# A four-layer decoder step on one core: the opening reordered, three modulation units in each gap, and another order of transfers behind the convolution

### What is the reference?

```python
def rms_norm(x, g):
    return x * lax.rsqrt(jnp.mean(x * x, axis=-1, keepdims=True) + EPS) * g

def adaln(c, w, b):                      # w: (1024, 6144)
    mod = jax.nn.silu(c) @ w + b
    return jnp.split(mod[:, None, :], 6, axis=-1)

def modulate(x, g, shift, scale):
    return rms_norm(x, g) * (1 + scale) + shift

def conv_mixer(h, buf, w_in, k, w_out):  # layer 0; w_in: (1024, 3072)
    b_gate, c_gate, u = jnp.split(h @ w_in, 3, axis=-1)
    u_ext = jnp.concatenate([buf, c_gate * u], axis=1)
    return (b_gate * depthwise_conv3(u_ext, k)) @ w_out, u_ext[:, -2:]

for i in range(4):                       # for the prompt and for the samples
    sh1, sc1, g1, sh2, sc2, g2 = adaln(c, ada_w[i], ada_b[i])
    x = x + g1 * mixer[i](modulate(x, norm1_g[i], sh1, sc1))
    x = x + g2 * (jnp.square(jax.nn.relu(modulate(x, norm2_g[i], sh2, sc2) @ mlp_w1[i])) @ mlp_w2[i])
```

### What does the change do?

Opening: only the first columns of the tables (identity, ones, eps) are loaded ahead; the rest, the conv state and twelve of the sixteen small vector loads come behind the first exponential. The first eight modulation units are four through the ring and four through `side`; TensorE works the first ones between the transposes of x. The norm's reciprocal stands ahead of the modulation. Only the first unit of `conv_in` (not two) is worked chunk by chunk behind the norm. Gaps: three side units instead of four; two more of each layer stand in the MLP (behind units 7 and 23). In the split norms, half a weight unit's high part moves behind the root on ScalarE, and its low part from behind chunk 1 to behind chunk 4 on VectorE. Transfers: behind the convolution the MLP's first weight units are issued ahead of the last side units, which TensorE also takes up earlier; some side units are issued one unit earlier.

```diff
-NCH = {"ada": [0] * KD}
+ADA_MAIN = 4
+NCH = {"ada": [0] * ADA_MAIN}
-SIDE_LAYER0 = (SIDE_PARTS - 1) * KD
+SIDE_FIRST = KD - ADA_MAIN
+SIDE_LAYER0 = SIDE_FIRST + (SIDE_PARTS - 1) * KD
-GAP_SIDES = 4
+GAP_SIDES = 3
+SIDE_BEHIND = sorted([*range(0, 32, 2), 7, 23])
...
 SyncE
-            for k in range(KD):
-                load(k, k % RING, 1, SIDE_COLS, ada[0, ...], first=k < RING)
+            for k in range(ADA_MAIN):
+                load(k, k % RING, 1, SIDE_COLS, ada[0, ...], first=True)
+            for v in range(SIDE):
+                load_first(v)
...
-                if l + 1 < DEPTH:
+                if 0 < l and l + 1 < DEPTH:
                     for x in range(SIDE):
                         load_side(l + 1, x)
                 for u in range(16):
                     load(b1 + u, (b1 + u) % RING, KD, 256, w1[:, :, u * 256:(u + 1) * 256])
+                    if l == 0 and u < 3:
+                        for v in (((0, 15),), ((1, 0), (1, 1)), ((1, 2),))[u]:
+                            load_side(*v)
                     side_behind(l, u)
...
-                elif u >= RING and u % 2 == 0:
-                    load_side(l + 1, GAP_SIDES + u // 2)
-                if u in (29, 31):
-                    load_side(l + 1, SIDE_LAYER - GAP_SIDES + (u - 29) // 2)
+                if u - RING in SIDE_BEHIND:
+                    load_side(l + 1, GAP_SIDES + SIDE + SIDE_BEHIND.index(u - RING))
...
                 load(U, U % RING, KD, 256, conv_in[:, :, u * 256:(u + 1) * 256])
+                if u == 0:
+                    for v in range(SIDE, SIDE_FIRST):
+                        load_first(v)
...
                 load_side(0, 11 + u)
-            load_side(0, 15)
             mlp(0)
...
 ScalarE
             act.dma_start(c_in[1:1 + NS, :], A["c_sample"]).then_inc(sem("c_landed"), 16)
-            act.dma_start(cv_in[0:2 * NS, :], A["state_conv"]...).then_inc(sem("c_landed"), 16)
-            act.dma_start(tab[:, :], A["tables"]).then_inc(sem("tables_landed"), 16)
-            act.dma_start(pages_sb[:, :], ...).then_inc(sem("tables_landed"), 16)
-            act.dma_start(mask_in[:, :], A["masks"]).then_inc(sem("masks_landed"), 16)
+            act.dma_start(tab[:, 0:first_tab], A["tables"][:, 0:first_tab]).then_inc(sem("ident_landed"), 16)
...
+            act.wait_ge(sem("start_turned"), 1)
+            act.activation(c_exp[:, 0, :], bank[5][:, 0:KD * (1 + NS)], ACT.Exp, scale=-1.0)...
+            act.dma_start(cv_in[0:2 * NS, :], A["state_conv"]...).then_inc(sem("conv_state_landed"), 16)
...
-                weights_hi(phase, 1, words=first_words(phase, 1), halves=(1,))
...
+                if ni:
+                    norm_std(ni)
+                if second:
+                    weights_hi(second, 1, words=first_words(second, 1), halves=(1,))
                 act.wait_ge(sem("mod_ready"), SIDE_PARTS * l + (SIDE_PARTS if w else 1))
...
 TensorE
-            pe.wait_ge(sem("tables_landed"), 32)
-            pe.wait_ge(sem("c_landed"), 48)
+            pe.wait_ge(sem("ident_landed"), 16)
+            pe.wait_ge(sem("c_landed"), 32)
...
+            turn_x(0)
+            turn_x(1)
+            pe.wait_ge(sem("silu_ready"), 1)
+            for k in range(ADA_MAIN):
+                weights(k)
+                modulation(0, k, ring[:, k % RING, :]).then_inc(sem("unit_done"), 1)
+                turn_x(2 + k)
+            turn_x(KD - 2)
+            turn_x(KD - 1)
...
+            for v in range(SIDE):
+                first_side(v)
             pe.wait_ge(sem("x_copied"), KD)
             norm(0, split=True)
+            pe.wait_ge(sem("conv_state_landed"), 16)
+            pe.wait_ge(sem("late_vecs_landed"), 16 * LATE_VEC_DMAS)
...
+            for v in range(SIDE, SIDE_FIRST):
+                first_side(v)
...
-            pairs("conv_in", 12, KD, ni=0, each=lambda u: side_unit(0, u))
+            pairs("conv_in", 12, KD, ni=0, each=after_conv_in, first=1)
...
-                side_unit(0, 12 + u)
+                for x in ((12, 13), (14,), (15,), ())[u]:
+                    side_unit(0, x)
...
 VectorE, in the norm
-                for k in range(KD):
-                    prompt(k)
-                    if k == 1:
-                        if split:
-                            low(0)
-                        if second:
-                            weights_lo(second, 1, words=first_words(second, 1), halves=(1,))
-                        sample(slice(2, KD))
-                    if split and k >= 2:
-                        low(k - 1)
+                prompt(0)
+                prompt(1)
+                if split:
+                    low(0)
+                    low_sample(slice(0, 2)).then_inc(sem("h_split"), 1)
+                sample(slice(2, KD))
+                if split:
+                    low(1).then_inc(sem("h_split"), 1)
+                for k in range(2, KD):
+                    prompt(k)
+                    if split:
+                        if k == 2:
+                            dve.wait_ge(sem("h_hi"), KD * split_norm(ni) + 3)
+                            low_sample(slice(2, KD))
+                        low(k).then_inc(sem("h_split"), 1)
+                    if second and k == 4:
+                        weights_lo(second, 1, words=first_words(second, 1), halves=(1,))
...
 VectorE, in the opening
+            norm_root(0)
+            weights_lo("conv_in", 0)
             modulated(0)
-            weights_lo("conv_in", 0)
-            weights_lo("conv_in", 1)
             norm(0, split=True)
...
-            for u in range(2, 10):
+            for u in range(1, 10):
                 weights_lo("conv_in", u)
```

More of the change, by code:

```diff
@@ L84 @@
 SIDE_COLS = 6 * D // SIDE_PARTS
-SIDE_LAYER0 = (SIDE_PARTS - 1) * KD
+SIDE_FIRST = KD - ADA_MAIN
+SIDE_LAYER0 = SIDE_FIRST + (SIDE_PARTS - 1) * KD
 SIDE_LAYER = SIDE_PARTS * KD
-GAP_SIDES = 4
+GAP_SIDES = 3
 GAP_FIRST = 1
+SIDE_BEHIND = sorted([*range(0, 32, 2), 7, 23])
 FIRST_WORDS = {"mla_qa": (SLOT, KD * P)}
 TAB, _n = {}, 0
-for _name, _k in (("ident", P), ("ones", P), ("halves", P), ("swa_prompt0", G * P), ("swa_prompt1", G * TP), ("mla_new", NS * SS), ("causal", P), ("cos", T), ("sin", T), ("rot", ROPE),
-                  ("pool_rc", 4 * 16), ("eps", 1)):
+for _name, _k in (("ident", P), ("ones", P), ("eps", 1), ("halves", P), ("swa_prompt0", G * P), ("swa_prompt1", G * TP), ("mla_new", NS * SS), ("causal", P), ("cos", T), ("sin", T), ("rot", ROPE),
+                  ("pool_rc", 4 * 16)):
     TAB[_name] = slice(_n, _n + _k)
@@ L334, in build @@
         acc_free = [sem(f"acc_free{i}") for i in range(4)]
-        VEC_DMAS = 16
+        VEC_DMAS, LATE_VEC_DMAS = 4, 12
         stores = [0]
@@ L419, in _, with side_slot, load_first @@
             ada = A["ada_w"].rearrange("l (k p) n -> l k p n", p=P)
-            for k in range(KD):
-                load(k, k % RING, 1, SIDE_COLS, ada[0, k:k + 1, :, 0:SIDE_COLS].rearrange("k p n -> p k n"), first=k < RING)
+            for k in range(ADA_MAIN):
+                load(k, k % RING, 1, SIDE_COLS, ada[0, k:k + 1, :, 0:SIDE_COLS].rearrange("k p n -> p k n"), first=True)
+            def side_slot(v):
+                if v >= SIDE:
+                    sp.wait_ge(sem("side_done"), v - SIDE + 1)
+            def load_first(v):
+                side_slot(v)
+                sp.dma_start(side[:, v % SIDE, :], ada[0, ADA_MAIN + v, :, 0:SIDE_COLS]).then_inc(sem(f"side_landed{v % SIDE}"), 16)
+            for v in range(SIDE):
+                load_first(v)
             def load_side(l, x):
                 v = side_no(l, x)
-                if v >= SIDE:
-                    sp.wait_ge(sem("side_done"), v - SIDE + 1)
+                side_slot(v)
                 if l == 2 and x == 0:
@@ L432, in load_side, with plain @@
                   .then_inc(sem(f"side_landed{v % SIDE}"), 16)
-            def plain(phase, w, n, kc=KD, cols=256, col0=0, sides=None):
+            def plain(phase, w, n, kc=KD, cols=256, col0=0, sides=None, first=0):
                 v = w.rearrange("(k p) n -> p k n", p=P)
-                for u in range(n):
+                for u in range(first, n):
                     U = UNIT0[phase] + u
@@ L440, in plain @@
                     load(U, U % RING, kc, width, v[:, :, c:c + width])
-                    if sides and u in (1, 3):
+                    if sides and u in (0, 2):
                         load_side(sides, SIDE_LAYER - 2 + u // 2)
@@ L543, in _ @@
             plain("mla_qa", A["mla_w_qa"][0], 2, sides=3)
-            plain("mla_kva", A["mla_w_kva"][0], 2)
+            plain("mla_kva", A["mla_w_kva"][0], 1)
             load_side(3, SIDE_LAYER - 1)
+            plain("mla_kva", A["mla_w_kva"][0], 2, first=1)
             plain("mla_qb", A["mla_w_qb"][0], 4, kc=3, cols=384)
@@ L711, in last_squares, with norm_std, norm @@
                 squares(ni, (7,))
-                weights_hi(phase, 1, words=first_words(phase, 1), halves=(1,))
-            def norm(ni, split=False):
```

(105 more changed lines are left out.)

22 lines of the change are left out of this document (9 added, 13 removed).

### What does the profiler show before the change?

How to read it: one execution, slowest core, us unless ns; L and a number is a source line. 1 busy time by engine, 2 the same in 40 slices (tenths; PEclk the granted TensorE clock), 3 DMA queues, 4 the chain that set the end, 5 groups by cost and what they waited for, 6 DMA issues and landing times.

```text
span 2222.5 us, 33644 instructions
## 1 busy us (share of the span) xinstructions
PE 2011.6 (91%) x13396; PEld 1720.5 (77%) x13396; DVE 1146.5 (52%) x1942; ACT 813.9 (37%) x1605; POOL 31.4 (1%) x57
## 2 busy tenths in 40 slices
PE   4797899999998877999977999988789999889997
PEld 1684799979986554999965999863568888669997
DVE  1462754458834434654357554467735555356532
ACT  1420443335433323443224443232435445235422
POOL 0000000000010000000000000000000000000000
PEclk9899999999997999999998999997789999799999
DMA  6774665554450997565664665632007677434442
GB/s 233 262 264 150 227 212 209 192 206 133 130 169 5 266 272 249 185 209 193 231 217 151 210 209 199 225 107 88 0 24 256 209 247 245 161 113 145 148 148 79
DMA packets 229511, 398.82 MB, mean 179 GB/s; under 512 B 9288, under 2 KB 195567, under 8 KB 215793
## 3 DMA queue, kind: packets, MB, share of 16 engines
q1 hardware_dynamic: 224912, 332.69, 45.2%
q0 software_dynamic: 3296, 59.76, 8.1%
q10 hardware_dynamic: 1161, 4.34, 0.6%
HBM read 391.23 MB, written 59.76 MB: 203 GB/s over the span
## 4 chain that ended last, share of the span: by engine, by line
PE 81%; DVE 9%; DMA 3%; ACT 3%; issue 2%; ACTq 0%; SPq 0%; POOL 0%; DVEq 0%; POOLq 0%
PE bank L1164 38%; PE bank L1070 11%; PE bank L1592 8%; PE bank L1083 4%; PE bank L1035 3%; PE bank L1139 3%; PE bank L1251 2%; DVE rstd L1846 2%; PE bank L1392 1%; DMA work<-in_ada_w 1%; PE bank L1622 1%; PE bank L1129 1%; PE bank L1296 1%; PE bank L1344 1%; PE bank L1308 1%
## 5 line engine op out<-in xcount | busy, mean ns | idle before, releaser
L1713 DVE TENSOR_TENSOR ring_lo<-ring,ring_hi 128x1024 fp32r<-128x1024 f32 (+1 forms) x324 | 380.1, 1213 | 365.3 <-ACT ring_hi L695 365.2
L695 ACT ACTIVATE ring_hi<-ring 128x1024 fp32r<-128x1024 f32 (+1 forms) x324 | 323.1, 1046 | 333.8 <-PE bank L1164 279.6
L1164 PE MATMUL bank<-hidden_hi,ring_hi 128*128 128x320 f32 x1024 | 318.9, 311 | 0.0
L1164 PE MATMUL bank<-hidden_hi,ring_lo 128*128 128x320 f32 x1024 | 316.4, 309 | 0.0
L1164 PE MATMUL bank<-hidden_lo,ring_hi 128*128 128x320 f32 x1024 | 316.3, 309 | 0.0
L1164 PE MATMUL bank<-h_hi,ring_hi 128*128 128x320 f32 x896 | 279.6, 312 | 0.1
L1164 PE MATMUL bank<-h_lo,ring_hi 128*128 128x320 f32 x896 | 276.2, 308 | 0.0
L1164 PE MATMUL bank<-h_hi,ring_lo 128*128 128x320 f32 x896 | 275.9, 308 | 0.0
L1164 PEld LDWEIGHTS bank<-hidden_hi,ring_hi 128*128 128x128 f32 x1024 | 192.2, 188 | 20.1 <-issue 20.1
L1164 PEld LDWEIGHTS bank<-hidden_lo,ring_hi 128*128 128x128 f32 x1024 | 192.3, 188 | 0.0
L1164 PEld LDWEIGHTS bank<-hidden_hi,ring_lo 128*128 128x128 f32 x1024 | 192.2, 188 | 0.0
(11 more groups left out here) (281 smaller groups left out, 3334.4 us busy)
## 6 DMA issues: line engine op xcount, KB each, us to landing
ring<-in_mlp_w SPq DMA_DIRECT2D x128, 1024.0 KB, 5.4
work<-in_ada_w SPq DMA_DIRECT2D x88, 1024.0 KB, 7.5
ring<-in_swa_w_qkv SPq DMA_DIRECT2D x18, 1024.0 KB, 5.0
out_swa_s<-in_state_swa POOLq DMA_DIRECT2D x8, 2016.0 KB, 9.7
ring<-in_conv_w_in SPq DMA_DIRECT2D x12, 1024.0 KB, 5.9
work<-in_state_swa SPq DMA_DIRECT2D x48, 256.0 KB, 8.8
work<-in_cache_mla SPq DMA_DIRECT2D x64, 160.0 KB, 2.2
ring<-in_ada_w SPq DMA_DIRECT2D x8, 1024.0 KB, 11.9
```

The lines of the kernel that those rows point to most:

```text
L695: act.activation(ring_hi[:, place, part], ring[:, s, part], ACT.Copy).then_inc(sem("weights_hi"), 1)
L1164: mm = pe.matmul(bank[a % 4][:, 0:T], w[:, k, :], x(k), start=first and k == 0 and j == 0, stop=last and k == KD - 1 and j == 2)
L1713: dve.tensor_tensor(ring_lo[:, s, part], ring[:, s, part], ring_hi[:, place, part], ALU.subtract)\
```

### How fast was the old version?

| | |
|---|---|
| median of three runs | 2223.14 us (2217.63 to 2225.77) |
| the profiled execution: its time, its span | 2224.36 us, 2222.5 us |
| busy: PE, PEld, DVE, ACT | 2011.6 (91%), 1720.5 (77%), 1146.5 (52%), 813.9 (37%) us |
| mean granted TensorE clock | 0.944 |
| PE busy, 0 to 75 us, in stretches of 15 us | 0.00, 6.24, 11.72, 6.55, 6.89 us |
| granted clock in the same stretches | 1.00, 1.00, 1.00, 0.71, 0.61 |
| PE busy, 212 to 216, 216 to 220, 220 to 224, 224 to 228 us | 1.30, 0.00, 0.00, 2.15 us |
| granted clock in these | 1.00, 0.82, 0.50, 0.50 |
| DMA over the span | 398.82 MB, mean 179 GB/s |

### What happened to the run time?

The kernel now needs 1.2% less time.

The median falls from 2224.45 to 2196.55 us (four executions of each; 2217.63 to 2226.06 and 2188.67 to 2200.69): a ratio of 0.9876, interval 0.9857 to 0.9896, so 27.9 us or 1.2% faster. The forecast was 2177 us.

The account below looks back on a forecast made before the run. The prediction took TensorE to be bound by what feeds it, not by transfer rate. Gains of 28 us (opening), 13 (behind the convolution) and 6 (later gaps), together 47, took 2223 to 2176 us; predicted 2177, range 2160 to 2197.

Parts of the forecast that it names:

- first two mechanisms: Opening: loads overlap with norm and transposes, 28 us; behind the convolution: MLP's first weights there in time, 13 us.
- the third sum: Gaps of later layers: shorter norm chain and one unit less gain about 1 us in each of six, 6 us.
- The convolution's end: Behind the convolution: with the MLP's weights in time, the last residual update starts near 211.8, not 225.8 us; 13 us gained.
- The opening: Start of kernel: overlapping loads with norm and transposes brings the first split product from 68.1 to near 38 us; 28 us net.
- The 2 us behind it: After the first split product: about 2 us go back, since the second weight unit is no longer split ahead.
- The mis-sized term: Start of kernel: about 11.6 MB land before the first split product, 29 us at 400 GB/s plus 2 us of start.
- the 7 us: Before the first split product: some 7 us for the last modulation unit, its transposition and the first chunk.
- The rate of the transfers: Start of kernel: loads were taken to run at 400 GB/s, so transfers were not the floor.
- The later gaps: Gaps of later layers: norm chain 1.5 us shorter and one 1 us unit moved out; about 1 us each, 6 us.
- The way to a slower kernel: Three layers: two added side units hold up weight loads, 11 us each time, giving 2242 us; chance of slower 0.02.

### Why the gain was real but smaller than forecast

The outcome: 27.9 us faster, where 46 to 47 were forecast, from three sums: 28 us in the opening, 13 behind the convolution, 6 in the later gaps. The main cause of the gain is that weights and modulation units are now in place when TensorE wants them: the reordered opening is worth 22.7 us and the transfer order behind the convolution 11.7, and the change of the later gaps takes 5 to 8 us back. Direction and first two mechanisms were right, and the third sum had the wrong sign. The time, 2196.6 us, lies within 1 us of the upper end of the stated range (2160 to 2197): that it fell inside is luck as much as judgement.

**The convolution's end: right.** The step said that the MLP's first weights were issued only when the last side unit had freed its slot, and that issuing them earlier takes 13 us from the gap. With this order alone on the kernel before, the time fell by 11.7 us (2225.6 to 2213.9, ratio 0.9936, interval 0.9913 to 0.9959), and the gap with its first two weight units went from 38.9 to 26.2 us. The gain wasn't given back later. One reading was off without touching the sum: the MLP's products were taken to start at 237.3 us, where they join the chain of waits, and the first of them starts at 234.4.

**The opening: the mechanism right, the size too large.** The step said that overlapping the loads with the norm and the transposes brings the first split product from 68.1 to 38 us and costs 2 us behind it, 28 us net. The kernel with the opening and the transfer order, but the old gaps and norm, took 2191.3 us, the one with the transfer order alone 2213.9 on the same chip: 22.7 us for the opening. The 2 us behind it came true: the stretch from there to the end of the MLP's first units is 172.5 us in the first of these and 170.3 in the second. In the traces with the new opening the first product starts at 43.5 to 45.7 us, not at 38.

The mis-sized term is the time at which the last transfer lands. The sum let 11.6 MB land by 31 us (2 us of start and 29 at 400 GB/s) and put 7 us behind that. At 31.2 us only the seventh modulation unit had landed. The eighth was issued at 27.7 us, when TensorE had done the first unit in `side` and its slot was free, and it landed at 36.65 us; by then 13.2 MB had moved, at a mean of 360 GB/s from the start, since the rest of the tables (1.1 MB) and parts of further convolution units went in between. From this landing to the first product 6.9 us pass, so the 7 us were right.

A second chain, which the sum didn't have, ends 1.4 us later still in this trace. It runs for 12.3 us from the seventh unit's landing to the first product: this unit and the norm's sum on TensorE to 34.0 us, the root, a reciprocal of 2.16 us and the split of the first weight unit of 2.36 us, to 39.2. Only then is VectorE free for the modulation, whose eighth unit TensorE had done at 37.8; then come the modulation and the first chunk. With the sum moved ahead of two of the units the wait behind the eighth unit fell from 5.8 to 4.5 us, yet the first product started at 43.5 us again and the time didn't move (2197.2 us): the eighth unit had landed at 37.1 us and was done at 39.0. From these traces both would have to go for a start at 38 us, and no run took away the late landing.

The rate of the transfers was near the 400 GB/s that the sum assumed: 399 GB/s from 15 to 30 us and 365 from 30 to 45, in the windows of the kernel after:

```profile
15.00:30.00 15.00, 12.01 (x64) 3.34 (x60) 5.78 (x14) 4.82 (x9) 0.00 (x0) 0.84 1.01 399
30.00:45.00 15.00, 6.70 (x38) 3.22 (x35) 9.94 (x17) 4.07 (x7) 0.00 (x0) 0.73 1.08 365
```

The Trainium skill ("DMA: Bandwidth & Descriptors", section "Where 436 GB/s comes from") puts the fabric's ceiling at 435 GB/s and the limit of HBM for each core at about 358, and says that the HBM side binds for transfers between HBM and SBUF; it also names a measurement of 425 GB/s for 16 MB. The trace differs from the first and stands nearer to the second: 399 GB/s over 15 us, above 358 and below 435, with one core at work in this program.

**The later gaps: wrong.** The step said that a norm's chain 1.5 us shorter and one unit less in the gap gain 1 us in each of six gaps, 6 us; the time of the moved units in the MLPs stood at nothing in it. With three units instead of four, the gap behind the first MLP is 1.8 us shorter (7.8 against 9.6), but 1.0 of it comes back as products that wait for their chunks (16.7 against 15.7 us), and the two units of each layer that moved into the MLPs cost 2.4 us there, where TensorE is busy all the time (230.3 us before, 232.7 after). That term, put at nothing, is the step that failed. In the gap the fourth unit had cost 0.8 us in all, products behind it included, and in two other gaps nothing (10.35 and 7.66 us with three units as with four): TensorE stands idle there anyway, 3.5 us behind the first MLP even with three units. With the gaps and the norm put back, the time was 5.3 us lower than with the whole change (2191.3 against 2196.6, and 2196.1 when the whole change was run again) and the three stages concerned 7.7 us shorter in the traces. So 6 us of gain were 5 to 8 of loss, relative to the kernel without this part: this is the largest error of the forecast.

The forecast also overlooked something in the norm's new order: from the third chunk on, each chunk is scaled by VectorE, rounded by ScalarE and subtracted by VectorE before the next is begun; in the kernel before, the subtraction came one chunk behind. VectorE waits 0.58 us in each, a chunk takes 1.46 us instead of 0.79, and that is longer than the 0.9 us (opening) or 1.3 us (later norms) that TensorE needs for its six or nine products of about 0.15 us each at the full clock (48 take 7.25 us). With the low part one chunk behind, the first unit of the opening took 9.1 instead of 11.8 us and the time was 2191.8 us, 4.8 below the whole change, with intervals that overlap by a little. The new order as a whole isn't shown to be a loss: with four units in the gaps the time was 2187.2 us with it and 2191.3 without, where the intervals overlap too.

**The way to a slower kernel** that was named (the added units stop the weight transfers behind them, 11 us each) didn't occur: TensorE is busy for all of the 232.7 us in which the MLPs of layers 0 and 1 run.

What stays open: the medians of single parts don't add up to the microsecond. With four units in the gaps the median was 2187.2 us, 9 us below the whole change, of which the traces show 2 to 7. The stage of the windowed attention took 394.1 to 404.5 us over the traces, with 3.3 to 14.5 us of waits for the stored values, and no run isolated it. In three traces of kernels that have the same code there (the whole change twice, and with the norm's sum moved) it took 394.1, 397.4 and 403.1 us, so single traces can't tell a few microseconds in it. The fastest execution of the kernel after was the one first traced (2188.7 of 2188.7 to 2200.7 us), so the span of a single trace is not the size of the gain: 35.7 us between the spans, 27.9 between the medians.

### What carries over to other kernels?

Work that fills a gap on the bounding engine costs little there (here 0 to 0.8 us for a unit) and is paid in full in a dense stretch (1.2 us, with the break in the run on top): before moving it out, ask whether the gap really gets shorter, and whether the work behind it then finds its inputs. In an in-order transfer queue, put what the next stage can't start without ahead of what merely fills slots; here that alone was worth 12 us. When two engines hand a chunk back and forth, keep one chunk in flight between them, and when overlapping an opening, count not the bytes alone: ask when the last transfer can be issued, and which small steps stand in series behind the one before it.

### What did the runs show of the hardware?

The same opening differed by 1.8 us between two traces of the kernel after, of which about 1.6 us are TensorE's clock and 0.2 the landing of the seventh unit. In one, the pair of matmuls that closes the norm's sum takes 0.70 us and in the other 1.27; the granted clock from 33 to 36 us is 1.00 in the first and 0.50 in the second. First, from TensorE's timeline:

```profile
32.63 0.81 PE L1137 MATMUL bank<-work,tab 128*128 128x320 f32 x2
33.28 0.70 PE L1139 MATMUL bank<-work,tab 128*128 128x320 f32 x2
```

then of the run again:

```profile
33.30 1.44 PE L1137 MATMUL bank<-work,tab 128*128 128x320 f32 x2
34.53 1.27 PE L1139 MATMUL bank<-work,tab 128*128 128x320 f32 x2
```

These are the two levels of 2.4 and 1.2 GHz: TensorE had waited for transfers between short units before, in both (3.4 and 3.9 us in three waits). The Trainium skill ("TensorE: Matmul & The Clock Gate", section "What's actually happening") says that the array's clock is throttled by default and released by activity; the traces agree: behind 5.8 us of idle time the first split products run at a granted clock of 0.50 (44 to 48 us), and at 1.00 from 60 us on. They also show that with an engine that idles between short units the level can go either way from one execution to the next.

A reciprocal of 128x320 float32 on VectorE took 2.15 us, where an addition of the same shape takes 0.49: in a norm's chain it is VectorE's longest single instruction.
